# The first piece of wk loaded by two transfers, of 120 and of 8 rows

## The diff under test

One piece, the first of wk, is loaded by two transfers instead of one: rows 0 to 119 and rows 120 to 127. Both raise the semaphore of the piece's slot by 16. The function landed(n) gives the count that TensorE waits for: for piece 34 it is 64 instead of 48, for piece 48 in the same slot 80 instead of 64, and for all others what it was.

```diff
+LIGHT = [FIRST_PIECE["wk"]]
+SPLIT = P - P // 16
+
+
+def landed(n):
+
+    return 16 * sum(2 if m in LIGHT else 1 for m in range(n % SLOTS, n + 1, SLOTS))
+
...
                 if n in subs:
                     sp.dma_start(ring[:, n % SLOTS, 0:D], subkeys[subs.index(n)]).then_inc(w_here[n % SLOTS], 16)
+                elif n in LIGHT:
+                    for rows in (slice(0, SPLIT), slice(SPLIT, P)):
+                        sp.dma_start(ring[rows, n % SLOTS], weights[n][rows]).then_inc(w_here[n % SLOTS], 16)
                 else:
                     sp.dma_start(ring[:, n % SLOTS], weights[n]).then_inc(w_here[n % SLOTS], 16)
...
                 n = FIRST_PIECE[name] + i
-                pe.wait_ge(w_here[n % SLOTS], 16 * (n // SLOTS + 1))
+                pe.wait_ge(w_here[n % SLOTS], landed(n))
                 return ring[:, n % SLOTS]
```

## The program it belongs to

```python
h = rmsnorm(x, ln_mix[l])
proj = h @ w_in[l]
...
x = x + z @ w_out[l]
h = rmsnorm(x, ln_cross[l])
x = x + cross_attn(h, rmsnorm(mem, ln_mem[l]), wq_x[l], wk_x[l], wv_x[l], wo_x[l])
h = rmsnorm(x, ln_ffn[l])
x = x + peer(h, peer_query[l], peer_subkeys[l], peer_u[l], peer_v[l])
...
def peer(h, w_query, sub_keys, expert_u, expert_v):   # per token and head
    s_top, i_top = lax.top_k(sc, PEER_TOPK)           # 16 of 128 in each half
    s_fin, pos = lax.top_k(cand, PEER_TOPK)           # 16 of the 256 pairs
    w = jax.nn.softmax(s_fin, axis=-1)
    u = expert_u[e_idx]
    act = jax.nn.gelu(jnp.einsum('td,thkd->thk', xc, u))
    return jnp.einsum('thk,thkd->td', w * act, expert_v[e_idx])
```

## The kernel as it stood

| | |
|---|---|
| time, median of 3 runs | 295.4 us (294.79 to 297.19) |
| span of the profiled execution, slowest core (core 4) | 291.8 us |
| spans of the 8 cores in it | 288.7 to 291.8 us |
| granted TensorE clock, die 0 / die 1 | 0.742 / 0.731 |
| TensorE busy | 185.2 us (63%) |
| VectorE busy | 114.7 us (39%) |
| ScalarE busy | 41.9 us (14%) |
| GpSimd busy | 47.7 us (16%) |
| read from HBM / written | 93.76 MB / 0.20 MB |

### Profiler output for the unedited kernel

How to read it: one execution, slowest core, us unless ns; L and a number is a source line. 1 busy time by engine, 2 the same in 40 slices (tenths; PEclk the granted TensorE clock), 3 DMA queues, 4 the chain that set the end, 5 groups by cost and what they waited for, 6 DMA issues and landing times.

```text
span 291.8 us, 3897 instructions; the slowest of 8 cores (288.7 to 291.8 us)
## 1 busy us (share of the span) xinstructions
PE 185.2 (63%) x1616; PEld 98.7 (34%) x1616; DVE 114.7 (39%) x274; ACT 41.9 (14%) x111; POOL 47.7 (16%) x55
## 2 busy tenths in 40 slices
PE   1499999499999968567687468530562423323334
PEld 0388887254564534103573216110110000000001
DVE  1900689125043131001110007578965454345362
ACT  2200313010126111010101011102110000000003
POOL 2441010000000000000000002771474434400000
PEclk9999999859999999755889757655555555555557
DMA  7999999999999999999999999999999999999980
GB/s 170 308 348 300 357 335 334 337 345 352 344 314 330 338 343 348 329 331 347 337 350 334 333 325 321 334 336 349 336 318 341 347 350 339 349 317 340 342 284 24
DMA packets 14165, 94.21 MB, mean 323 GB/s; under 512 B 1775, under 2 KB 2168, under 8 KB 3268
## 3 DMA queue, kind: packets, MB, share of 16 engines
q1 hardware_dynamic: 8784, 60.00, 61.5%
q0 software_dynamic: 5216, 33.89, 34.3%
q10 hardware_dynamic: 148, 0.08, 0.1%
HBM read 93.76 MB, written 0.20 MB: 322 GB/s over the span
## 4 chain that ended last, share of the span: by engine, by line
DMA 58%; PE 24%; SPq 6%; DVE 6%; issue 3%; ACT 1%; POOL 1%; DVEq 0%
DMA ring<-in_weights 24%; DMA ring<-in_experts,arena 23%; PE bank L314 20%; DMA ring<-in_subkeys 12%; SPq L244 5%; PE bank L564 1%; POOL ring L281 1%; DVE arena L942 1%; SPq L247 1%; DVE arena L875 1%; PE bank L418 1%; PE bank L507 1%; PE bank L466 1%; DVE arena L872 1%; ACT arena L605 0%
## 5 line engine op out<-in xcount | busy, mean ns | idle before, releaser
L314 PE MATMUL bank<-ring,arena 128*32 128x256 f32 (+3 forms) x704 | 68.7, 418 | 13.0 <-DMA ring<-in_weights 7.9
L564 PE MATMUL bank<-ring,arena 128*32 128x256 f32 x256 | 34.5, 634 | 60.7 <-DVE arena L936 60.7
L281 POOL DMA_INDIRECT ring<-in_experts,arena x34 | 37.8, 1113 | 171.9 <-DVE arena L919 137.6
L942 DVE SCALAR_TENSOR_TENSOR arena<-ring,arena 128x1024 f32<-128x1024 f32 x32 | 39.2, 1226 | 36.4 <-DMA ring<-in_experts,arena 36.2
L314 PEld LDWEIGHTS bank<-ring,arena 128*32 128x32 f32 (+1 forms) x704 | 32.8, 127 | 44.4 <-issue 23.4
L564 PEld LDWEIGHTS bank<-ring,arena 128*32 128x32 f32 x256 | 6.5, 141 | 88.5 <-DVE arena L936 88.5
L314 PE MATMUL bank<-arena,ring 128*128 128x256 f32 x128 | 31.1, 408 | 3.9 <-DMA ring<-in_weights 3.9
L314 PEld LDWEIGHTS bank<-arena,ring 128*128 128x128 f32 x128 | 26.3, 207 | 9.1 <-issue 5.0
L314 PE MATMUL bank<-ring,xg 128*32 128x256 f32 x192 | 16.8, 487 | 10.7 <-DMA ring<-in_weights 10.7
L711 ACT ACTIVATE arena<-arena 128x1 f32<-128x1 f32 x32 | 6.5, 203 | 74.5 <-DVE arena L942 74.5
L314 PEld LDWEIGHTS bank<-ring,xg 128*32 128x32 f32 x192 | 6.2, 130 | 19.1 <-DMA ring<-in_weights 14.6
(11 more groups left out here) (177 smaller groups left out, 153.3 us busy)
## 6 DMA issues: line engine op xcount, KB each, us to landing
ring<-in_weights SPq DMA_DIRECT2D x54, 1024.0 KB, 32.7
x_sb<-in_xT SPq DMA_DIRECT2D x2, 512.0 KB, 5.9
mem_sb<-in_mem SPq DMA_DIRECT2D x1, 1024.0 KB, 36.4
ring<-in_subkeys SPq DMA_DIRECT2D x2, 512.0 KB, 32.7
ring<-in_experts,arena POOLq DMA_INDIRECT x34, 31.8
arena<-past_rows POOLq DMA_DIRECT2D x4, 56.0 KB, 7.7
out<-arena SPq DMA_DIRECT2D x1, 128.0 KB, 1.7
pack<-in_packed SPq DMA_DIRECT2D x1, 93.5 KB, 2.6
```

The costliest lines, as they stand in the source:

```text
L281: pool.indirect_dma_start(dst, None, table, bass.IndirectOffsetOnAxis(ap=index.bitcast(u32), axis=0)).then_inc(here, 16)
L314: return nc.tensor.matmul(o, lhsT, rhs, start=start, stop=stop)
L564: last = nc.tensor.matmul(y[j * OWN:(j + 1) * OWN, 0:T].rearrange("p (b c) -> p b c", c=P), l["cd"][:, n % 4, :], v[:, j], start=False, st ...
L942: STT(out=l["junk"], in0=ring[:, slot(n), 0:D], scalar=1.0, in1=l["H"], op0=ALU.mult, op1=ALU.mult, accum_out=l["dots"][:, n:n + 1]).then_ ...
```

## Forecast, written ahead of the run

The prediction took the DMA engines to bound the kernel everywhere. It weighed -1.0 us if the spared engine ends last against +0.4 us otherwise, took -0.4 us in the mean, and expected 295.0 us, range 293.2 to 296.8.

## Timing with the edit

Change in run time: +0.88%.

The kernel with the divided piece takes 298.4 us (median of 17 runs, 296.04 to 299.67) against 295.5 us before (17 runs, 294.02 to 297.51). The ratio is 1.0088, 95% interval 1.0066 to 1.0109: 1.9 to 3.2 us slower.

A forecast was written before the change was run, and what follows sets the result against it.

The forecast's parts named there:

- a small gain: Whole kernel: -0.4 us in the mean, between -1.0 us with a laggard spared and +0.4 us without.
- What bounds the kernel: Whole kernel: DMA engines limit it everywhere, 90% busy or more in 37 of 40 slices, 94.21 MB at about 340 GB/s.
- How the rows are dealt out: Divided wk piece: 120 rows go eight to an engine on 15 engines, the last 8 one each on eight engines.
- What a packet costs after the change: Divided wk piece: load alone shifts; spared engine saves 64 KB, 3.1 us; eight engines get 8 KB more, 0.4 us.
- The gain it allowed for: End of the DMA stream: -1.0 us if the spared engine ends last; a laggard is at most about 1 us behind.
- A piece that lands late: Divided wk piece: it may land a little earlier or later; with 14 slots ahead, that costs nothing lasting.
- The strongest way to the slower side: Rows 120 to 127: all 8 land on one engine, 64 KB more, ending 3.1 us later, 298.5 us; slower overall: chance 0.06.

## Looking back

### Why the prediction was wrong

The prediction said 295.0 us, 293.2 to 296.8, within 1%. The kernel took 298.4 us, 1.0088 times the time before: within 1%, but 1.6 us above the upper end of the range, and slower where a small gain was forecast.

**What bounds the kernel: right.** The prediction took the DMA engines as the limit everywhere. They are busy nearly throughout, and the kernel ends with the last gathers. So what is lost in the middle of the stream is still missing at the end. Half of 94.2 MB had moved about 2.5 us late in the median core, and 3.3 us was its loss at the end of the profiled spans.

**How the rows are dealt out: right.** It expected the 120 rows on 15 engines, 8 to each, and the last 8 on eight engines. The packets show it: one small packet ends an engine's part of a transfer, and the count rises by 15 + 8 - 16 = 7. The 120 rows loaded alone have 15 such packets, the 8 rows alone 8. The Trainium skill (DMA: Bandwidth & Descriptors, the section on why a semaphore rises by 16) states the rule that gives these numbers, the largest number up to 16 that divides the rows, and the trace agrees.

**What a packet costs after the change: the step that failed.** The sum moved rows from one engine to others and gave each the duration that it had before, so eight engines with 8 KB more made 0.4 us. But the duration itself changed. From 118 to 126 us the 8 KB packets took some 570 to 610 ns in the mean instead of 380 to 396; the fastest take 309. The engines stayed busy (DMA share 0.98 before, 1.01 after, on the slowest core of each) and moved 216 GB/s instead of 333. Eight microseconds at 117 GB/s less than before are 0.94 MB, 2.8 us at 338 GB/s. Right behind it, where packets ran at 317 ns for a while, 6 us at 365 instead of 322 GB/s gave back 0.26 MB, 0.8 us. What stays, 2.0 us of the 3.3 us by which the median span grew, is the main cause of the slowdown: packets of unchanged size that took 1.6 times as long.

It comes from how rows and engines are placed in the 120-row transfer, not from the division as such. With the piece divided by columns, all 128 rows in both transfers, the kernel took 295.5 us, ratio 0.9985 to the kernel before (296.0 us when run beside it). With the 120 rows alone it was still slow, 297.3 us; with the 8 rows alone it was faster than before, 293.0 us. With 112 and 16 rows, which leave every engine its 8 rows, it was slow again, 297.4 us. And loading 64 rows of each of four pieces took 298.1 us when they were rows 0 to 63 and 289.9 us when they were rows 32 to 95, with equal counts and bytes. These two differ in the partitions written and in the rows read from HBM, which always go together here; a kernel that changes only one of them was not run.

So that the place of the rows decides is shown; what the engines meet on is not. The Trainium skill has a map of ports, groups of partitions that share one way into SBUF, and it fits in part. The Trainium skill (SBUF — State Buffer, the DMA port swizzle) says that partitions p and p+32 within each half of 64 share one of 16 ports. The Trainium skill (DMA: Bandwidth & Descriptors, the descriptor swizzle) says that in a transfer of 128 rows each engine writes partitions of one port, its own. What follows for other sizes is an estimate from that map, if each engine there takes consecutive rows: 8 rows cross two ports and engines four apart meet on one, two to a port; with rows 0 to 63 it is again two to a port, and with 32 to 95 one. The traces agree with that: from 118 to 126 us the 8 KB packets took 604 ns with the 120 and 8 rows and 693 ns with rows 0 to 63, but 402 ns with rows 32 to 95, near the 388 ns of the kernel before (means, median of the cores). They agree less with 112 rows. There each engine has 7, and by the same estimate only 2 to 4 of 16 engines that keep in step would share a port; yet packets took 568 ns. The engines do not keep in step (the first and last completion of one piece lie 4 us apart even before the change), which may be why, but no run shows it. Which engine wrote which partition is not in the records either, so the ports stay an inference.

**The gain it allowed for: not there.** It gave somewhat more than even weight to the spared engine being the one that ends last, worth 1.0 us. Of the piece that follows the divided one, the first engine is done at 120.0 us on core 3 and the next at 126.0 (on the other cores 0.7 to 4.7 us apart): one engine runs ahead of the others. The transfers still land when the other fifteen are done.

**A piece that lands late: not harmless.** It said that with 14 slots ahead a late piece costs nothing lasting. TensorE did wait at little cost: 24.4 us in all for weights on core 3, against 22.5 us on core 4 of the kernel before. But where the stream runs out and the gathers of the experts' rows begin, DMA engines now stand idle. The DMA share from 178 to 200 us falls from 0.98 to 0.92 in the mean of the cores, 1.3 us, and to 0.81 on the slowest one, 4 us. Since the slowest of eight cores is timed, this can add to the cost.

The trace suggests how: the first gather waits for indices that are computed from late pieces, so when the engines are out of step, those in front have run out of weights before it comes. It is issued at 178.3 to 180.6 us before and at 180.6 to 185.9 us after, and between the first and the last completion of a piece, for pieces 36 to 52 (the divided one is 34), lay 4.1 us in the median before (2.9 to 6.1) and 7.1 us after (4.5 to 11.8). But the slow packets are not needed for it. With the 8 rows alone no packet was slow, and still the completions lay 6.6 us apart and the DMA share was 0.92 in the mean, down to 0.79 on one core; with the piece divided by columns it was 5.0 us and 0.96. Yet the first was faster by 2.3 of the 2.9 us that its missing bytes are worth, and the second took the time of the kernel before. So what sets this second loss, and how much of the slowdown (298.4 against 295.5 us) is its doing, stays open.

**The strongest way to the slower side: right time, wrong reason.** It named 298.5 us for the case that the 8 rows land on one engine. Eight engines took them, and alone they slowed no packet. That 298.5 is so near the measured 298.4 is luck.

### What to carry to other kernels

Where transfers fill the chip's queues, the rows of a transfer to SBUF have a right place: all 128 partitions ran at full rate here, and 64 rows from partition 32 near it, but with 120, 112 or 64 rows from partition 0 packets took 1.5 to 1.8 times as long in the mean as before, and 55 to 70% of the bytes flowed. To divide a piece, try its columns first: that cost nothing here. And a busy share near 1 does not say that bytes flow: read it with the GB/s beside it, and look for a slice where the two part.

### What the hardware showed that was not expected

- One badly placed transfer of under 1 MB slowed the whole queue for some 8 us. In that time 1.7 MB moved, so packets of other pieces were slow too; that they met those of the badly placed one at the same ports is a guess that fits, and not shown.
- Right behind the disturbance 98% of the packets took under 330 ns, and core 4 moved 408 GB/s for 6 us, against a usual 340 with 70% of such packets. So the steady 340 GB/s are not the most that the engines can move.
- Engines that have come out of step stay so: the 7.1 us between the first and the last completion of a piece did not shrink from piece 36 to piece 52. They also come out of step where no packet is slow (6.6 us with the 8 rows alone).
